# Both input projections of a two-layer decoder step: 1088 columns in three parts in place of four

## The chip, the core and the metric

The kernel runs on one core of a Trainium2 chip. The metric is the device time of one execution in microseconds (us); lower is better. The core has a matrix engine (TensorE, PE in the profile), a vector engine (VectorE, DVE), an activation engine (ScalarE, ACT), GpSimd (POOL), and SP, which issues most DMAs. A matmul multiplies a stationary operand of up to 128x128, which a weight load (PEld) brings into the array, with a moving operand that streams past it column by column, and adds into PSUM. PSUM has eight banks of 512 float32 values per partition; one matmul writes within one bank.

## The reference

One inference step of a latent attention layer followed by a gated linear recurrence layer, for a prompt of 1024 tokens and for 8 sequences of 8 new tokens, so 1088 rows in all. What matters here is the first product of each layer:

```python
h = rmsnorm(x, g) * (1 + scale[:, None, :]) + shift[:, None, :]   # per layer, prompt and sample
u = h @ w_in                             # layer 0: 1024 x 1856, layer 1: 1024 x 2048
q_a, kv_a, k_pe, z = jnp.split(u, ...)   # layer 0; z is used as silu(z)
xb, z = jnp.split(u, 2, axis=-1)         # layer 1; xb goes through a causal convolution of width 4
```

## The kernel before

The kernel is a row of stages. Behind each, `part_over` clears the semaphores and all engines meet at a barrier. Each stage has a hand-written program per engine; an engine executes its program in order, and semaphores tie the programs together.

`input_projection` runs twice, as "in0" (15 chunks) and "in1" (16 chunks). A chunk is 128 output features. Activations are kept transposed, features on partitions and the T = 1088 rows along the free dimension, so a chunk of u is a tile of 128 x 1088. The 1024 input features are KC = 8 steps of 128. To keep float32 accuracy, each operand is split into a high part in a reduced format and a low part, the remainder, and `split_matmul` (lines 78 to 82) forms three products: high x high (line 80), high weight x low x (line 81), low weight x high x (line 82). Each of its matmuls has a weight load of its own.

PE (`one`, lines 459 to 473): per chunk it waits for the chunk's two weight parts and, from the third chunk on, for u_out of two chunks earlier. Then for each of the 8 k-steps it goes through four parts q of TQ = 272 columns. Part q of chunk m goes to bank 4 * (m % 2) + q, so two chunks alternate between the two halves of PSUM. Only in chunk 0 it also waits, per k-step, for x_lo. The last matmul of a chunk raises u_done. Chunks from the third on run in a loop of two.

ACT: `split` (line 355) copies a chunk's weights into the high part once the chunk two earlier is done; `evacuate` (lines 357 to 360) copies a finished chunk from four banks into u_T with one instruction, through Silu for the gate chunks, and raises u_out. In the first eight chunks of "in1", `keep_conv` (line 364) stores the convolution's result. At the start of a stage ACT rounds x to x_hi, k-step by k-step (line 370).

DVE: `split` (line 403) forms the low part of the weights, line 413 that of x; in "in1" `conv` (lines 419 to 438) runs the convolution of chunks 0 to 7, after u_out.

SP: `load` (line 322) fetches 512 KB of weights per chunk into one of two buffers, once the split of the chunk two earlier is done. POOL scales the sample rows at the start of a stage and does nothing afterwards.

Of the kernel before, what the change touches and what calls it, by code (L numbers as in the profile page):

```python
# [19 lines left out]
ACT = mybir.ActivationFunctionType  # L20
AX = mybir.AxisListType
F32, F32R, BF16, I32 = mybir.dt.float32, mybir.dt.float32r, mybir.dt.bfloat16, mybir.dt.int32
ds = bass.ds
# [5 lines left out]
NS = NB * NTOK  # L29
T = NP + NS  # L30
TQ = T // 4
NT = 9
H, NOPE, ROPE, VD = 8, 128, 64, 128
QL, KVL = 512, 256
# [34 lines left out]
def quarters(region):  # L69

    return region[:, :, 0:TQ]

def rows4(ap):
    return ap.rearrange("p (a b) -> p a b", a=4)
# [194 lines left out]
def input_projection(nc, bank, io, k, name, layer, weights, xn_T, u_T, n_m, z_m, back, branch=None):  # L270
# [6 lines left out]
    with ExitStack() as ctx:  # L277
        sb = lambda n, shape, dt=F32: ctx.enter_context(nc.sbuf_tensor(f"{name}_{n}", shape, dt))
        sem = lambda n: k["semaphore"](f"{name}_{n}")
        x_hi, x_lo = sb("x_hi", [P, KC, T], F32R), sb("x_lo", [P, KC, T], F32R)  # L280
        w_raw = sb("w_raw", [P, 2, KC, P])
        w_hi, w_lo = sb("w_hi", [P, 2, KC, P], F32R), sb("w_lo", [P, 2, KC, P], F32R)
        w_in = [sem(f"w_in{b}") for b in range(2)]
        w_hi_done, w_lo_done, u_done, u_out = sem("w_hi_done"), sem("w_lo_done"), sem("u_done"), sem("u_out")
        h_prompt, h_sample, hi_done, lo_done, h_scaled = (sem(n) for n in ("h_prompt", "h_sample", "hi_done", "lo_done", "h_scaled"))
        shift, gs, feat = k["shift"], k["gs"], k["feat"]
        if branch:
# [23 lines left out]
        with nc.Block() as block:  # L311
# [37 lines left out]
            @block.scalar  # L349
            def _(act):  # L350
                def split(m, b, half, wait=True):
                    act.wait_ge(w_in[b], half * 16 + 16)
                    if wait:
                        act.wait_ge(u_done, m - 1)
                    act.activation(w_hi[:, b, :, :], w_raw[:, b, :, :], ACT.Copy).then_inc(w_hi_done, 1)  # L355

                def evacuate(m, b, z):
                    act.wait_ge(u_done, m + 1)
                    act.activation(rows4(u_T[:, ds(m, 1), :].rearrange("p o t -> p (o t)")),
                                   quarters(bank[:, 4 * b:4 * b + 4, :]), ACT.Silu if z else ACT.Copy).then_inc(u_out, 1)  # L360

                def keep_conv(m, b):
                    act.wait_ge(conv_own, m * CONV_OPS + CONV_OPS)
                    act.activation(u_T[:, ds(m, 1), :].rearrange("p o t -> p (o t)"), xc[:, b, :], ACT.Copy).then_inc(xc_kept, 1)

                split(0, 0, 0, False)
                for kc in range(KC):
                    act.wait_ge(h_prompt, kc + 1)
                    act.wait_ge(h_sample, kc + 1)
                    act.activation(x_hi[:, kc, :], xn_T[:, kc, :], ACT.Copy).then_inc(hi_done, 1)  # L370
                split(1, 1, 0, False)
                if branch:
                    act.wait_ge(hist_ps, 1)
                    act.activation(hist[:], bank[:, 7, 0:256].rearrange("p (c r) -> p c r", c=KC), ACT.Copy).then_inc(hist_sb, 1)
                    act.wait_ge(dve_rate, 2)
                    act.activation(t8[:, 1, :], t8[:, 0, :], ACT.Exp, scale=-1.0).then_inc(act_rate, 1)

                for first, end in spans:
                    with act.Fori(first, end) as i:
                        split(i * 2, 0, i)  # L380
                        evacuate(i * 2 - 2, 0, 2 * first - 2 >= z_m)
                        split(i * 2 + 1, 1, i)
                        evacuate(i * 2 - 1, 1, 2 * first - 1 >= z_m)
                        if branch and first == 1:
                            keep_conv((i - 1) * 2, 0)
                            keep_conv((i - 1) * 2 + 1, 1)
                if n_m % 2:
                    split(n_m - 1, 0, n_m // 2)
                for m in range(2 * (n_m // 2) - 2, n_m):
                    evacuate(m, m % 2, True)  # L390

            @block.vector
            def _(dve):
                def affine(kc):

                    dve.tensor_scalar(xn_T[:, kc, 0:NP], xn_T[:, kc, 0:NP], gs[:, layer, kc, 0:1], shift[:, layer, kc, 0:1],
                                      ALU.mult, ALU.add).then_inc(h_prompt, 1)

                def split(m, b, half, wait=True):
                    dve.wait_ge(w_hi_done, m + 1)  # L400
                    if wait:
                        dve.wait_ge(u_done, m - 1)
                    dve.tensor_tensor(w_lo[:, b, :, :], w_raw[:, b, :, :], w_hi[:, b, :, :].bitcast(F32), ALU.subtract  # L403
                                      ).then_inc(w_lo_done, 1)

                split(0, 0, 0, False)
                for kc in range(KC):
                    if kc == 0:
                        affine(0)
                    if kc + 1 < KC:  # L410
                        affine(kc + 1)
                    dve.wait_ge(hi_done, kc + 1)
                    dve.tensor_tensor(x_lo[:, kc, :], xn_T[:, kc, :], x_hi[:, kc, :].bitcast(F32), ALU.subtract).then_inc(lo_done, 1)  # L413
                split(1, 1, 0, False)
                if branch:
                    softplus_rate(dve, Chain(dve, dve_rate), feat, t8, branch["rate"], act_rate, branch["rate_done"])
                    dve.wait_ge(hist_sb, 1)

                def conv(ch, c):

                    own = Chain(dve, conv_own, ch * CONV_OPS)
                    x = u_T[:, ds(ch, 1), :].rearrange("p o t -> p (o t)")
                    out = xc[:, c, :]
                    out_s = out[:, NP:T].rearrange("p (b t) -> p b t", t=NTOK)
                    tap = lambda w: feat[:, ds(ch + (F_CW + 8 * w), 1)]
                    dve.wait_ge(u_out, ch + 1)
                    own.done(dve.tensor_copy(pad[:, :, 0:CW - 1], hist[:, ds(ch, 1), 0:24].rearrange("p o (b w) -> p (o b) w", w=CW - 1)))
                    own.done(dve.tensor_copy(pad[:, :, CW - 1:], x[:, NP:T].rearrange("p (b t) -> p b t", t=NTOK)))
                    own.done(dve.tensor_scalar(out, x, tap(CW - 1), feat[:, ds(ch + F_CB, 1)], ALU.mult, ALU.add))
                    for w in range(CW - 1):  # L430
                        n = CW - 1 - w
                        own.wait()
                        own.done(dve.scalar_tensor_tensor(out[:, n:NP], x[:, 0:NP - n], tap(w), out[:, n:NP], ALU.mult, ALU.add))
                        own.done(dve.scalar_tensor_tensor(out_s, pad[:, :, w:w + NTOK], tap(w), out_s, ALU.mult, ALU.add))
                    own.done(dve.tensor_copy(last[:, ds(ch, 1), 0:3].rearrange("p o w -> p (o w)"), x[:, NP - 3:NP]))
                    own.done(dve.tensor_copy(last[:, ds(ch, 1), 3:27].rearrange("p o (b w) -> p (o b) w", w=3), pad[:, :, NTOK:NTOK + 3]))
                    own.wait()
                    assert own.n == CONV_OPS

                for first, end in spans:  # L440
                    with dve.Fori(first, end) as i:
                        for b in range(2):
                            split(i * 2 + b, b, i)
                            if branch and first == 1:
                                conv(i * 2 + (b - 2), b)
                        if branch and first == 1:
                            dve.wait_ge(xc_kept, i * 2)
                if n_m % 2:
                    split(n_m - 1, 0, n_m // 2)

            @block.tensor
            def _(pe):
# [6 lines left out]
                def one(m, b, half, first=False):  # L459
                    if branch and first and m == 1:  # L460
                        pe.wait_ge(hist_sb, 1)
                    pe.wait_ge(w_hi_done, m + 1)
                    pe.wait_ge(w_lo_done, m + 1)
                    if not first:
                        pe.wait_ge(u_out, m - 1)
                    for kc in range(KC):
                        if first and m == 0:
                            pe.wait_ge(lo_done, kc + 1)
                        for q in range(4):
                            rows = slice(TQ * q, TQ * q + TQ)  # L470
                            mm = split_matmul(pe, bank[:, 4 * b + q, 0:TQ], w_hi[:, b, kc, :], w_lo[:, b, kc, :],
                                              x_hi[:, kc, rows], x_lo[:, kc, rows], kc == 0, kc == KC - 1)
                    mm.then_inc(u_done, 1)

# [1413 lines left out]
```

## Time and profile before

| | |
|---|---|
| median of three runs | 1651.73 us (1650.97 to 1655.79) |
| profiled execution | 1653.92 us, span 1652.1 us |
| mean granted TensorE clock | 0.917 |
| PE busy | 1407.8 us, 85% of the span |
| DVE, ACT, POOL busy | 44%, 32%, 11% |
| matmuls of the two projections | 2976, about 290 ns each |

```text
span 1652.1 us, 25746 instructions
## 1 busy us (share of the span) xinstructions
PE 1407.8 (85%) x10571; PEld 1123.3 (68%) x10571; DVE 729.0 (44%) x1001; ACT 522.6 (32%) x741; POOL 181.8 (11%) x164
## 2 busy tenths in 40 slices
PE   3669999759999998979999999799599997910897
PEld 1249999648788787864555555478499997910685
DVE  1142010344426242548878876222275302369432
ACT  3412121223424243432222222334332322471432
POOL 0010000000000000003323320012200000054121
PEclk7759999869999999998999999899799998965899
DMA  9921110021001012317888773443211111000421
GB/s 321 377 73 52 39 49 14 27 66 33 1 25 32 25 32 76 113 48 279 309 319 284 308 310 139 124 157 121 61 52 38 40 36 51 0 0 0 169 102 63
DMA packets 102799, 180.38 MB, mean 109 GB/s; under 512 B 14757, under 2 KB 68907, under 8 KB 94538
## 3 DMA queue, kind: packets, MB, share of 16 engines
q1 hardware_dynamic: 88906, 95.50, 18.2%
q0 software_dynamic: 13824, 83.89, 13.3%
q8 instruction: 51, 0.84, 0.2%
q14 instruction: 18, 0.15, 0.0%
HBM read 162.10 MB, written 14.65 MB: 107 GB/s over the span
## 5 line engine op out<-in xcount | busy, mean ns | idle before, releaser
L80 PE MATMUL bank<-in_x_hi,in_w_hi 128*128 128x272 f32 x992 | 289.9, 292 | 19.5 <-DVE in_x_lo L413 19.4
L82 PE MATMUL bank<-in_x_hi,in_w_lo 128*128 128x272 f32 x992 | 288.9, 291 | 0.0
L81 PE MATMUL bank<-in_x_lo,in_w_hi 128*128 128x272 f32 x992 | 287.5, 290 | 0.0
L80 PEld LDWEIGHTS bank<-in_x_hi,in_w_hi 128*128 128x128 f32 x992 | 188.7, 190 | 20.1 <-issue 19.5
L81 PEld LDWEIGHTS bank<-in_x_lo,in_w_hi 128*128 128x128 f32 x992 | 189.0, 191 | 0.0
L82 PEld LDWEIGHTS bank<-in_x_hi,in_w_lo 128*128 128x128 f32 x992 | 188.5, 190 | 0.0
L1217 PE MATMUL bank<-u_T,q_rows 32*64 32x512 f32 x2560 | 145.7, 604 | 0.0
L403 DVE TENSOR_TENSOR in_w_lo<-in_w_raw,in_w_hi 128x1024 fp32r<-128x1024 f32 x31 | 38.0, 1225 | 239.5 <-ACT in_w_hi L355 239.4
L80 PE MATMUL bank<-out_w_hi,out_g_hi 128*128 128x512 f32 (+1 forms) x288 | 115.2, 400 | 10.8 <-DVE out_w_lo L1458 10.8
L846 PE MATMUL bank<-u_T,ckv_page 128*128 128x272 f32 (+1 forms) x512 | 119.3, 393 | 3.1 <-DVE q_lo L775 3.1
L81 PE MATMUL bank<-out_w_lo,out_g_hi 128*128 128x512 f32 (+1 forms) x288 | 114.0, 396 | 0.0
L82 PE MATMUL bank<-out_w_hi,out_g_lo 128*128 128x512 f32 (+1 forms) x288 | 113.7, 395 | 0.0
L846 PEld LDWEIGHTS bank<-u_T,ckv_page 128*128 128x128 f32 x512 | 97.6, 192 | 22.9 <-DVE q_lo L775 4.8
L355 ACT ACTIVATE in_w_hi<-in_w_raw 128x1024 fp32r<-128x1024 f32 x31 | 32.8, 1059 | 245.0 <-PE bank L82 203.4
L1217 PEld LDWEIGHTS bank<-u_T,q_rows 32*64 32x64 f32 x2560 | 55.6, 135 | 78.7 <-issue 78.7
L1123 DVE STREAM_TRANSPOSE u_T<-ckv_pages 128x1024 f32<-128x1024 f32 x80 | 92.4, 1212 | 8.6 <-PE bank L1217 8.6
L1092 ACT ACTIVATE u_T<-bank 128x512 f32<-128x512 f32 x64 | 34.8, 595 | 189.4 <-PE bank L1227 189.4
L971 POOL DMA_INDIRECT u_T<-in_cache_kpe,page_parts x32 | 30.1, 942 | 545.3 <-DMA g_mid<-u_T 533.9
L917 PE MATMUL bank<-p_T,v_all 128*128 128x256 f32 (+1 forms) x320 | 70.0, 366 | 7.5 <-ACT p_T L758 7.5
L80 PEld LDWEIGHTS bank<-out_w_hi,out_g_hi 128*128 128x128 f32 (+1 forms) x288 | 53.3, 185 | 27.3 <-issue 7.8
L758 ACT ACTIVATE p_T<-bank 128x512 f32<-128x512 f32 (+2 forms) x96 | 43.6, 489 | 87.5 <-PE bank L904 87.5
L1240 PE MATMUL bank<-ckv_pages,u_T 128*64 128x256 f32 x640 | 71.3, 381 | 0.0
(256 smaller groups left out, 2396.6 us busy)
## 6 DMA issues: line engine op xcount, KB each, us to landing
u_T<-in_w_ada SPq DMA_DIRECT2D x12, 2048.0 KB, 15.1
in_w_raw<-in_r_w_in SPq DMA_DIRECT2D x16, 512.0 KB, 3.8
in_w_raw<-in_a_w_in SPq DMA_DIRECT2D x15, 512.0 KB, 4.0
x_tiles<-in_x_prompt SPq DMA_DIRECT2D x8, 512.0 KB, 10.0
g_mid<-u_T SPq DMA_DIRECT2D x4, 1024.0 KB, 4.0
out_w_raw<-in_a_w_o SPq DMA_DIRECT2D x8, 512.0 KB, 6.0
u_T<-g_mid SPq DMA_DIRECT2D x8, 512.0 KB, 5.6
out_x_in<-in_x_prompt SPq DMA_DIRECT2D x8, 512.0 KB, 4.5
```

The source lines that it names most:

```text
L80: pe.matmul(out, w_hi, x_hi, start=start, stop=False)
L81: pe.matmul(out, w_hi, x_lo, start=False, stop=False)
L82: return pe.matmul(out, w_lo, x_hi, start=False, stop=stop)
L355: act.activation(w_hi[:, b, :, :], w_raw[:, b, :, :], ACT.Copy).then_inc(w_hi_done, 1)
L403: dve.tensor_tensor(w_lo[:, b, :, :], w_raw[:, b, :, :], w_hi[:, b, :, :].bitcast(F32), ALU.subtract).then_inc(w_lo_done, 1)
L758: act.activation(p_T[:, 4 * g:4 * g + n, slot:slot + P], bank[:, 4 + gi % 2, 0:P * n].rearrange("p (j q) -> p j q", q=P), ACT.Copy).then_i ...
L846: mm = pe.matmul(r[:, q, 0:cols], weights(c), x[:, c, cols * q:cols * q + cols], start=(c == 0), stop=(c == nch - 1))
L917: mm = pe.matmul(bank[:, 6 + bp % 2, q], v_all[:, j, v], p_T[:, j, q], start=(j == 0), stop=(j == top))
L1092: act.activation(probT(q), bank[:, PT_BANK + q % 2, :], ACT.Copy).then_inc(pt_sb, 1)
L1123: dve.transpose(k_T(n, s).rearrange("p (j e) -> p j e", e=ROPE), src).then_inc(kt_set[s], 1)
L1217: mm = pe.matmul(bank[half, r, :], qr[rows, pr % 2, cb, half], keys, start=(cp == 0 and hb == 0), stop=(cp == CPS - 1 and hb == 1), tile_p ...
L1240: mm = pe.matmul(out[half, :], probT(q)[:, P * j + HALF * s:P * j + HALF * s + HALF], pages(x)[:, s, 4 * q + j, :], start=(q == 0 and j == ...
```

## The change

A constant TT = 364 is added. PE goes through three parts of 364, 364 and 360 columns, in banks 4 * b, 4 * b + 1 and 4 * b + 2. ACT evacuates a chunk with two instructions, first the two parts of 364 and then the part of 360; the first raises a new semaphore u_part, the second u_out. PE and the convolution on DVE wait for both. Weights, splits, loads and the order of the chunks stay.

```diff
+TT = 364
@@ input_projection
                 def evacuate(m, b, z):
                     act.wait_ge(u_done, m + 1)
-                    act.activation(rows4(u_T[:, ds(m, 1), :].rearrange("p o t -> p (o t)")),
-                                   quarters(bank[:, 4 * b:4 * b + 4, :]), ACT.Silu if z else ACT.Copy).then_inc(u_out, 1)
+                    u = u_T[:, ds(m, 1), :].rearrange("p o t -> p (o t)")
+                    act.activation(u[:, 0:2 * TT].rearrange("p (a b) -> p a b", a=2), bank[:, 4 * b:4 * b + 2, 0:TT],
+                                   ACT.Silu if z else ACT.Copy).then_inc(u_part, 1)
+                    act.activation(u[:, 2 * TT:T], bank[:, 4 * b + 2, 0:T - 2 * TT], ACT.Silu if z else ACT.Copy).then_inc(u_out, 1)
...
+                    dve.wait_ge(u_part, ch + 1)
                     dve.wait_ge(u_out, ch + 1)
...
                     if not first:
+                        pe.wait_ge(u_part, m - 1)
                         pe.wait_ge(u_out, m - 1)
...
-                        for q in range(4):
-                            rows = slice(TQ * q, TQ * q + TQ)
-                            mm = split_matmul(pe, bank[:, 4 * b + q, 0:TQ], w_hi[:, b, kc, :], w_lo[:, b, kc, :],
+                        for q in range(3):
+                            rows = slice(TT * q, min(TT * q + TT, T))
+                            mm = split_matmul(pe, bank[:, 4 * b + q, 0:rows.stop - rows.start], w_hi[:, b, kc, :], w_lo[:, b, kc, :],
                                               x_hi[:, kc, rows], x_lo[:, kc, rows], kc == 0, kc == KC - 1)
```

## Rows read from the trace of the kernel before

**Rows 1.** Page, busy us (share of the span) and instructions of each engine.

```profile
PE 1407.8 (85%) x10571; PEld 1123.3 (68%) x10571; DVE 729.0 (44%) x1001; ACT 522.6 (32%) x741; POOL 181.8 (11%) x164
```

**Rows 2.** Page, costliest groups: count, busy us, mean ns, idle before and its releaser.

```profile
L80 PE MATMUL bank<-in_x_hi,in_w_hi 128*128 128x272 f32 x992 | 289.9, 292 | 19.5 <-DVE in_x_lo L413 19.4
L82 PE MATMUL bank<-in_x_hi,in_w_lo 128*128 128x272 f32 x992 | 288.9, 291 | 0.0
```

**Rows 3.** Stretches: us, busy (count) of PE, PEld, DVE, ACT, POOL, clock, DMA, GB/s.

```profile
118.00:123.00 5.00, 4.75 (x21) 4.78 (x22) 5.00 (x7) 2.50 (x3) 0.00 (x0) 0.50 0.10 28
133.00:302.00 169.00, 169.00 (x1343) 169.00 (x1342) 15.93 (x13) 30.12 (x29) 0.00 (x0) 1.00 0.14 38
1193.50:1198.20 4.70, 4.53 (x20) 4.56 (x21) 4.70 (x7) 2.29 (x3) 0.00 (x0) 0.50 0.05 13
1208.20:1390.00 181.80, 181.80 (x1442) 181.59 (x1440) 65.68 (x123) 45.96 (x43) 0.00 (x0) 1.00 0.13 38
```

**Rows 4.** Waits of PE in 118 to 303 and 1192 to 1391: total, times, longest.

```profile
PE bank L80 <- DVE in_x_lo L413: 12.4, 1, 12.4
...
PE bank L80 <- DVE in_x_lo L413: 7.0, 1, 7.0
```

**Rows 5.** Timeline, ACT, end of first stage: start, us, instruction, [idle before <-releaser].

```profile
290.43 1.08 ACT L359 ACTIVATE u_T<-bank 128x1088 f32<-128x1088 f32 x1 [10.02 <-PE bank L82]
302.54 1.08 ACT L359 ACTIVATE u_T<-bank 128x1088 f32<-128x1088 f32 x1 [11.02 <-PE bank L82]
304.37 2.02 ACT L542 ACTIVATE squares<-u_T 128x2176 f32<-128x2176 f32 x1 [0.75 <-PEq L1761]
```

**Rows 6.** Timeline, PE, output projection of layer 0: first and tenth of ten matmuls.

```profile
1094.07 0.39 PE L80 MATMUL bank<-out_w_hi,out_g_hi 128*128 128x512 f32 x1
...
1096.11 0.39 PE L80 MATMUL bank<-out_w_hi,out_g_hi 128*128 128x512 f32 x1
```

**Rows 7.** Timeline, PE, attention scores: four steps of 512 columns, four of 384.

```profile
504.86 0.39 PE L81 MATMUL bank<-k_lo,q_hi 128*128 128x512 f32 x1
...
505.78 0.34 PE L80 MATMUL bank<-k_hi,q_hi 128*128 128x384 f32 x1
...
506.48 0.34 PE L890 MATMUL bank<-kpe_ll,q_stack 128*128 128x384 f32 x1
```

**Rows 8.** Timeline, PE, gate products of layer 1: first and last of 51.

```profile
1417.74 0.29 PE L82 MATMUL bank<-xc_hi,g_w_lo 128*128 128x272 f32 x1
...
1423.99 0.29 PE L81 MATMUL bank<-xc_lo,g_w_hi 128*128 128x272 f32 x1
```

**Rows 9.** Timeline, PE, start of second stage at clock 0.50: 17 steps.

```profile
1194.03 0.43 PE L81 MATMUL bank<-in_x_lo,in_w_hi 128*128 128x272 f32 x1
...
1197.88 0.43 PE L80 MATMUL bank<-in_x_hi,in_w_hi 128*128 128x272 f32 x1
```

**Rows 10.** Timeline, PE, k-step 6 of chunk 0 in either stage.

```profile
129.72 0.39 PE L80 MATMUL bank<-in_x_hi,in_w_hi 128*128 128x272 f32 x1
129.95 0.28 PE L81 MATMUL bank<-in_x_lo,in_w_hi 128*128 128x272 f32 x1
...
1204.73 0.29 PE L82 MATMUL bank<-in_x_hi,in_w_lo 128*128 128x272 f32 x1
1205.13 0.39 PE L80 MATMUL bank<-in_x_hi,in_w_hi 128*128 128x272 f32 x1
```

**Rows 11.** Timeline, ACT, copies of PSUM with fewer columns, after the first stage.

```profile
347.57 0.43 ACT L554 ACTIVATE rows_out<-bank 64x320 f32<-64x320 f32 x1 [1.08 <-DMA out<-rows_out]
359.74 0.60 ACT L724 ACTIVATE ckv_page<-bank 128x512 f32<-128x512 f32 x1 [6.96 <-PE bank L854]
```

**Rows 12.** Timeline, ACT and DVE, chunks with convolution in the second stage.

```profile
1232.67 1.06 ACT L355 ACTIVATE in_w_hi<-in_w_raw 128x1024 fp32r<-128x1024 f32 x1 [2.31 <-PE bank L82]
1233.63 1.06 ACT L359 ACTIVATE u_T<-bank 128x1088 f32 x1
...
1233.85 1.23 DVE L403 TENSOR_TENSOR in_w_lo<-in_w_raw,in_w_hi 128x1024 fp32r<-128x1024 f32 x1 [4.73 <-ACT in_w_hi L355]
```

More of the change, by code:

```diff
@@ L283, in input_projection @@
         w_in = [sem(f"w_in{b}") for b in range(2)]
-        w_hi_done, w_lo_done, u_done, u_out = sem("w_hi_done"), sem("w_lo_done"), sem("u_done"), sem("u_out")
+        w_hi_done, w_lo_done, u_done, u_out, u_part = sem("w_hi_done"), sem("w_lo_done"), sem("u_done"), sem("u_out"), sem("u_part")
         h_prompt, h_sample, hi_done, lo_done, h_scaled = (sem(n) for n in ("h_prompt", "h_sample", "hi_done", "lo_done", "h_scaled"))
```

## The prediction

> **What bounds the kernel now.** I began with the busy shares: TensorE (PE) holds 85% of the span, no other engine half of it [rows 1]. The costliest groups say where: three of 992 matmuls each, lines 80, 81 and 82, reading in_x_hi and in_w_hi or their low parts, 128x272 [rows 2] (the first and the last of the three stand there). These are the two input projections, 2976 matmuls, each with its own weight load. The table of stretches then gives the state of both stages [rows 3]: from 133 to 302 us and from 1208.2 to 1390 us PE is busy all the time, at granted clock 1.00, with 1343 and 1442 matmuls, while DVE is busy 36% of the second stretch and less of the first, and ACT a quarter at most. The waits confirm it: in either stage PE waits for another engine long enough to be listed just once, at the start, for the first x_lo [rows 4]. So the end of each stage is set by how fast PE starts one matmul after another, and the busy time of a matmul (about 290 ns) is not that figure, because neighbours overlap. The rest of the kernel follows each stage: all engines meet at a barrier behind it, and the next stage's first work is ACT's at 304.37, 0.75 us after the last evacuation [rows 5].
>
> **The pace of a matmul.** ACT's evacuation starts when a chunk's last matmul is done. From 290.43 to 302.54 one whole chunk of 96 matmuls passed: 12.11 us, 126.1 ns each [rows 5]; the second stage's 1442 in 181.8 us give the same [rows 3]. For other column counts at clock 1.00 I read start to start: 512 columns in the output projection, same three products, nine steps in 2.04 us, 226.7 ns [rows 6]; 384 columns in the attention scores, four steps in 0.70 us, 175 ns [rows 7]; 272 columns in the gate products, 50 steps in 6.25 us, 125.0 ns [rows 8]. Between 272 and 512 columns, 240 more columns cost 100.6 ns, 0.419 ns a column, close to one column per cycle of the 2.4 GHz level (0.4167). Taking 0.4167, what is left per matmul whatever its columns is 126.1 - 113.3 = 12.8 ns here, 13.3 at 512, 15.0 at 384, 11.7 in the gates. At half clock (1.2 GHz) 17 steps take 3.85 us, 226.5 ns, which is 272 columns with nothing left over [rows 9]; there fewer matmuls save nothing.
>
> **The change, part by part.**
>
> *Three parts in place of four.* The columns stay 1088; per chunk, k-step and product one matmul and one weight load go. Now a group of four costs 4 x 126.1 = 504.4 ns. Afterwards it is 1088 x 0.4167 = 453.3 ns of columns and three fixed costs, for 364 columns a size that no row shows. The bounds: a straight line through 272 and the 384 columns of the scores gives 364 columns 166.3 ns and 360 columns 164.5, a group of 497.1, saving 7.3; the gates' 11.7 gives 488.4, saving 16.0. I take 13.3, from the 512 rows: 493.2, saving 11. The reason against 384, though it is the nearer count: in that stage 512 columns also take longer, four steps from 504.86 to 505.78 in 0.92 us, 230 ns against 226.7 [rows 7], so that stage adds some 3 ns of its own.
>
> *How many groups save.* There are 24 per chunk. In chunk 0 of each stage the first 20 or so matmuls run at clock 0.50 [rows 3], and PE then catches up with the splitting of x: both stages show it waiting for x_lo of k-step 6, at 129.72 and at 1205.13, there with a step of 0.40 us in place of 0.126 [rows 10]. What is saved before that point becomes a longer wait. So k-steps 6 and 7 of chunk 0 count, 6 groups, with 14 full chunks in the first stage and 15 in the second: 2 x 6 + 29 x 24 = 708 groups. 708 x 11 ns = 7.8 us; by the bounds 5.2 and 11.3.
>
> *Two evacuations in place of one.* ACT now takes 1.06 to 1.08 us for 1088 columns. 512 columns take 0.60 and 320 take 0.43 [rows 11], 0.89 ns a column and 0.15 fixed, so 728 take 0.80 and 360 take 0.47, and as successive instructions overlap by about 0.1 (the split of 1232.67 lasts 1.06, the next starts 0.96 later [rows 12]) the pair ends about 0.1 later than now. In a chunk this is hidden: ACT waits 2.3 us for PE even in the busiest part of the second stage [rows 12], and 10.0 us before the evacuation at 290.43 [rows 5]; without that cover it would be 29 x 0.1 = 2.9 us. The banks are wanted again only a chunk later. Only each stage's last evacuation is on the path: 2 x 0.1 = 0.2 us lost.
>
> *The wait on u_part.* ACT does the two in order, so u_part is raised before u_out, and the second wait ends last. On DVE the convolution of the chunk is queued behind it and ACT's copy of xc behind that; DVE idles 4.7 us per chunk there [rows 12]. On PE a whole chunk of matmuls is queued behind, but what is awaited was ready ten microseconds earlier, and three such waits per chunk already cost nothing: no idle time in 169 us [rows 3]. I count zero. A wait that shows costs a refill, 0.1 us by the step after 129.72 (0.23 in place of 0.126), up to the 0.27 lost at 1205.13 [rows 10]; on 29 chunk heads 2.9 to 7.8 us.
>
> *No other queue.* SP's weight loads wait for the split of a chunk two earlier, as now, and no transfer moves relative to its stage. A chunk becomes 12.11 - 24 x 0.011 = 11.84 us, which DVE and ACT keep up with.
>
> **Sum:** -7.8 + 0.2 = -7.6 us. The profiled execution took 1653.92 us around a span of 1652.1, so it would take 1646.3. It lies 2.2 above the median of the three runs, 1651.73; against that median I forecast **1644.1 us**, 1640.6 to 1646.7 by the bounds alone. A measurement of this kernel can tell about 0.3%, 5 us, from no change.
>
> **The rivals.**
>
> *The fixed cost is mostly no cost per matmul.* If most of the 12.8 ns came with the columns, or with moving to another bank, a longer part would pay it too. If only 2.5 ns of it went with each matmul, 708 x 2.5 = 1.8 us would be saved: 1650.1 us, within 0.3%. For it: the gate products, six matmuls to a bank in place of three, have 1.1 ns less. Against it: 512 columns pay 13.3, barely more than 272 [rows 5, 6]. The Trainium skill gives this very figure: TensorE: Matmul & The Clock Gate, section "Wait — 56ns, not 53.3ns?", puts the fixed part of a warm back-to-back matmul at about 2.5 ns and none at the cold clock. The trace agrees on the cold clock (226.5 ns [rows 9]) and differs on the warm one (12.8 and 13.3).
>
> *The waits at the chunk heads show.* With four waits and fewer matmuls queued per chunk PE's queue might no longer hide them: 2.9 to 7.8 us, up to the whole gain, so 1647 to 1652. Against it: idle 0.0 with three.
>
> *Slower: the new parts begin at bad addresses.* Parts now start every 1088 bytes, a multiple of 64; the new ones at 1456 and 2912, which are not. If reading fetched whole blocks of 64 bytes, the three parts would stream 368, 384 and 368 columns, 13.3 ns more per group: 2.3 lost in place of 11 saved, 1651.73 + 1.6 + 0.2 = 1653.5 us. It turns to a loss where the fixed part of the new matmuls exceeds (504.4 - 453.3) / 3 = 17.0 ns on average, and past 0.3% at 19.2. No moving operand of the three-product rows starts off such a bound, so nothing in the profile speaks for it. SBUF — State Buffer of the Trainium skill, section "Specifications (TRN2)", states lines of 16 bytes, of which 1456 is 91 whole ones; no run here has shown it either way.
>
> **How the numbers follow.** Forecast 0.74, the fixed cost that is none 0.11, visible waits 0.07, bad addresses 0.08. The three runs of the kernel before span 4.8 us by themselves, which comes on top of the bounds; the range 1639.5 to 1650 holds the forecast and most of the two cases that eat part of the gain. Faster by over 0.3% needs 5 us: nearly all of the forecast and a little of the waits, 0.75. Slower by over 0.3% is the worse half of the bad addresses, 0.04. The rest is 0.21.
>
> **What would show it.** In the profile after: 744 matmuls on each of lines 80 to 82 for in_x_hi and its partners; between evacuations of the last two chunks about 11.84 us (12.1: the first rival; over 12.11: the addresses); steps of 165.0 ns at 364 columns and 163.3 at 360, and equal extra on all three parts (more on the second and third alone: the addresses); PE without idle time through chunk heads; two evacuations that end 1.2 us after the chunk; both stages about 3.8 us shorter, and the stages between as long as before. The forecast is wrong if the fixed part of a 364-column matmul is far from 13.3 ns, or if stages that the change doesn't touch move by more than a few us.

## The result, and the profile after

The changed kernel took 1649.55 us (median of 12 runs, 1645.53 to 1651.89) beside 1653.01 us before (12 runs): ratio 0.9976, 95% interval 0.9965 to 0.9987, about 4 us less. Two later comparisons, on chips 2 and 0, gave 0.9961 (0.9946 to 0.9976) and 0.9960 (0.9947 to 0.9973), about 6.5 us less each. The prediction said 7.6 us less. So the direction and the mechanism hold, the forecast was too large, and the first comparison alone shows half of it. The forecast time, 1644.1 us, was counted from a median of three runs, 1651.73 us, which lies 1.3 us below that of the twelve.

The page of the changed kernel, costliest groups (count, busy us, mean ns, idle before):

```profile
L81 PE MATMUL bank<-in_x_hi,in_w_hi 128*128 128x364 f32 x744 | 246.7, 332 | 19.2 <-DVE in_x_lo L416 19.2
L83 PE MATMUL bank<-in_x_hi,in_w_lo 128*128 128x364 f32 x744 | 245.7, 330 | 0.0
```

These answer to [rows 2]: 744 in place of 992, as predicted, each some 40 ns longer (a third of the 744 have 360 columns; lines 80 to 82 are 81 to 83 now). 3 x 744 x 330 ns against 3 x 992 x 291 would be 130 us less; the durations overlap, and the span says 2.1.

The table of stretches, columns as in [rows 3]:

```profile
118.00:123.00 5.00, 4.39 (x15) 4.43 (x16) 5.00 (x7) 2.36 (x3) 0.00 (x0) 0.50 0.18 53
123.00:125.00 2.00, 2.00 (x9) 2.00 (x9) 2.00 (x4) 1.11 (x2) 0.00 (x0) 0.58 0.00 0
133.00:300.00 167.00, 167.00 (x1012) 166.71 (x1010) 15.93 (x13) 30.93 (x43) 0.00 (x0) 1.00 0.14 38
...
1208.20:1387.00 178.80, 178.80 (x1083) 178.54 (x1081) 66.37 (x123) 46.84 (x58) 0.00 (x0) 1.00 0.13 38
```

PE is still busy without a gap at clock 1.00 in both stages, and DVE and ACT are as far from it as before. The waits of PE, one per stage, are those of [rows 4]:

```profile
PE bank L81 <- DVE in_x_lo L416: 12.3, 1, 12.3
...
PE bank L81 <- DVE in_x_lo L416: 6.9, 1, 6.9
```

ACT at the end of the first stage, the counterpart of [rows 5]:

```profile
288.15 0.78 ACT L361 ACTIVATE u_T<-bank 128x728 f32<-128x728 f32 x1 [9.75 <-PE bank L83]
288.82 0.47 ACT L363 ACTIVATE u_T<-bank 128x360 f32<-128x360 f32 x1
300.04 0.78 ACT L361 ACTIVATE u_T<-bank 128x728 f32<-128x728 f32 x1 [10.75 <-PE bank L83]
300.71 0.46 ACT L363 ACTIVATE u_T<-bank 128x360 f32<-128x360 f32 x1
301.94 5.73 ACT L547 ACTIVATE squares<-u_T 128x2176 f32<-128x2176 f32 x2 [0.76 <-PEq L1766]
```

A chunk passes in 11.89 us, where it was 12.11. From the first evacuation after the last chunk to the next stage's work it is 1.90 us, before 1.83: the second evacuation costs 0.07.

For a finer pace I take the first matmul of a chunk and the one ten chunks later, in the second stage, first of the kernel before and then of the changed one:

```profile
1220.36 0.29 PE L80 MATMUL bank<-in_x_hi,in_w_hi 128*128 128x272 f32 x1
...
1341.43 0.29 PE L80 MATMUL bank<-in_x_hi,in_w_hi 128*128 128x272 f32 x1
```

```profile
1220.37 0.33 PE L81 MATMUL bank<-in_x_hi,in_w_hi 128*128 128x364 f32 x1
...
1339.30 0.33 PE L81 MATMUL bank<-in_x_hi,in_w_hi 128*128 128x364 f32 x1
```

121.07 and 118.93 us: 12.107 and 11.893 us per chunk, 0.214 less. With 29 full chunks the pace gives 6.2 us. Per matmul it is 126.1 and 165.2 ns, of which 12.8 and 14.1 ns lie above 0.4167 ns a column. The predicted chunk was 11.84.

Where the first comparison's other 2 us are: the first and the last matmul of either stage, before and after, give the length of the stages.

```profile
118.25 0.57 PE L80 MATMUL bank<-in_x_hi,in_w_hi 128*128 128x272 f32 x1 [12.35 <-DVE in_x_lo L413]
...
302.21 0.29 PE L82 MATMUL bank<-in_x_hi,in_w_lo 128*128 128x272 f32 x1
...
1193.67 0.56 PE L80 MATMUL bank<-in_x_hi,in_w_hi 128*128 128x272 f32 x1 [7.01 <-DVE in_x_lo L413]
...
1389.73 0.29 PE L82 MATMUL bank<-in_x_hi,in_w_lo 128*128 128x272 f32 x1
```

```profile
118.61 0.64 PE L81 MATMUL bank<-in_x_hi,in_w_hi 128*128 128x364 f32 x1 [12.31 <-DVE in_x_lo L416]
...
299.67 0.33 PE L83 MATMUL bank<-in_x_hi,in_w_lo 128*128 128x360 f32 x1
...
1193.69 0.64 PE L81 MATMUL bank<-in_x_hi,in_w_hi 128*128 128x364 f32 x1 [6.94 <-DVE in_x_lo L416]
...
1386.71 0.33 PE L83 MATMUL bank<-in_x_hi,in_w_lo 128*128 128x360 f32 x1
```

Together 183.96 + 196.06 = 380.0 us before and 181.06 + 193.02 = 374.1 after: 5.9 us less, 2.9 in the first stage and 3.0 in the second, where 3.8 each were predicted. (In chunk 0 the full clock came later in this execution: from 123 to 125 us the granted clock was 0.58, where it was 0.98 before. From its first matmul to that of chunk 1, chunk 0 took 0.14 and 0.20 us longer than before in the two stages.) The rest of the span, in which nothing was changed, was 1272.1 us before and 1275.9 after. That rest is what the experiments had to explain.

### The profile page after: what moved, and what is told of

The parts are those of the page before. It is cut to its first block and busy times, and to the rows that moved or that the text cites. A ratio compares the mean times of both kernels' runs of the same rounds, so it can differ in the third digit from the quotient of the medians.

```text
span 1650.0 us, 24348 instructions
## 1 busy us (share of the span) xinstructions
PE 1404.6 (85%) x9827; PEld 1117.7 (68%) x9827; DVE 729.3 (44%) x1001; ACT 524.7 (32%) x772; POOL 182.0 (11%) x164
## 5 line engine op out<-in xcount | busy, mean ns | idle before, releaser
L81 PE MATMUL bank<-in_x_hi,in_w_hi 128*128 128x364 f32 x744 | 246.7, 332 | 19.2 <-DVE in_x_lo L416 19.2
L83 PE MATMUL bank<-in_x_hi,in_w_lo 128*128 128x364 f32 x744 | 245.7, 330 | 0.0
L82 PE MATMUL bank<-in_x_lo,in_w_hi 128*128 128x364 f32 x744 | 245.0, 329 | 0.0
L81 PEld LDWEIGHTS bank<-in_x_hi,in_w_hi 128*128 128x128 f32 x744 | 141.6, 190 | 19.4 <-issue 19.4
L82 PEld LDWEIGHTS bank<-in_x_lo,in_w_hi 128*128 128x128 f32 x744 | 141.5, 190 | 0.0
L83 PEld LDWEIGHTS bank<-in_x_hi,in_w_lo 128*128 128x128 f32 x744 | 141.4, 190 | 0.0
L1128 DVE STREAM_TRANSPOSE u_T<-ckv_pages 128x1024 f32<-128x1024 f32 x80 | 92.4, 1212 | 8.6 <-PE bank L1222 8.6
L1388 POOL TENSOR_TENSOR out_x_new<-out_x_new,out_x_in 128x1024 f32<-128x1024 f32 (+1 forms) x18 | 43.0, 2387 | 258.9 <-DVE out_x_new L1475 258.9
```

Source lines behind the costliest of these rows:

```text
L81: pe.matmul(out, w_hi, x_hi, start=start, stop=False)
L82: pe.matmul(out, w_hi, x_lo, start=False, stop=False)
L83: return pe.matmul(out, w_lo, x_hi, start=False, stop=stop)
L1128: dve.transpose(k_T(n, s).rearrange("p (j e) -> p j e", e=ROPE), src).then_inc(kt_set[s], 1)
L1388: pool.tensor_tensor(x_new[0:n, b, :], x_new[0:n, b, :], x_in[0:n, b, :], ALU.add).then_inc(added, 1)
```

## The experiments

The theory after the result: the gain is that of the pace, 6.2 us less 0.1 or 0.2; the fixed part of a matmul (its step to the next start less 0.4167 ns a column; the expectations call it the extra) is 14.1 ns and not 13.3 at these sizes; and what was missing outside the stages is spread between runs. The rivals: the two evacuations and the new waits cost about 2 us; parts that start off a 64-byte bound cost time; moves between banks cost time; a part of the gain is really lost elsewhere. The chunk times in the expectations were read from ACT's rows and are 0.006 us above those from PE's; the steps between them are the same.

**The handshake alone.** Four parts of 272 with two evacuations of two banks each, and both new waits:

```diff
-                    act.activation(u[:, 0:2 * TT].rearrange("p (a b) -> p a b", a=2), bank[:, 4 * b:4 * b + 2, 0:TT],
+                    act.activation(u[:, 0:2 * TQ].rearrange("p (a b) -> p a b", a=2), bank[:, 4 * b:4 * b + 2, 0:TQ],
...
-                        for q in range(3):
-                            rows = slice(TT * q, min(TT * q + TT, T))
+                        for q in range(4):
+                            rows = slice(TQ * q, TQ * q + TQ)
```

> Four parts of 272 columns as before, with the change's two evacuations per chunk and both of its new waits. If the two evacuations and the waits are hidden, as the prediction says: a chunk stays at 12.11 us, PE has no idle time at chunk heads, and the time is that of before, 0 to +0.4 us. If they cost what is missing of the gain (about 2 us between the 6.2 us that the pace of the matmuls gives and the 4 us that the times show): +1.5 to +3 us, with gaps over 0.2 us at chunk heads or a longer end of either stage.

Ratio 1.0002 (0.9991 to 1.0012). Ten chunks took 121.06 us, 12.106 each as far as these rows tell, and the stretch from 1212 to 1390 us is without idle time on PE:

```profile
1223.13 0.29 PE L81 MATMUL bank<-in_x_hi,in_w_hi 128*128 128x272 f32 x1
...
1344.19 0.29 PE L81 MATMUL bank<-in_x_hi,in_w_hi 128*128 128x272 f32 x1
```

```profile
1212.00:1390.00 178.00, 178.00 (x1414) 178.00 (x1413) 65.55 (x118) 46.07 (x58) 0.00 (x0) 1.00 0.13 38
```

From chunk 1 on every k-step took 1513 or 1514 ns from its first matmul to that of the next, those at the heads of chunks too; in the changed kernel's own trace it is 1486 or 1487 ns. So the waits and the second evacuation are hidden, as predicted, and the rival "visible waits" falls.

**Starts on and off a 64-byte bound.** Parts of 384, 384 and 320 (on), and four parts of 274, 274, 274 and 266 (off):

```diff
-TT = 364
+TT = 384
```

> Three parts as in the change, of 384, 384 and 320 columns, so that each starts at a multiple of 64 bytes (1536 and 2944). If the extra of a new matmul (14.1 ns on average in the change, 12.8 at 272) comes from the starts at 1456 and 2912 bytes: the extra falls to 12.8 to 13.3 ns, a chunk takes 11.80 to 11.84 us, and the time is 2 us below that of the change. If it grows with the columns of a matmul and not with the start: the extra stays about 14 ns, a chunk at 11.88 to 11.90 us, and the time is that of the change within 1 us.

> Four parts, of 274, 274, 274 and 266 columns, the later three starting at 1096, 2192 and 3288 bytes, none a multiple of 64; evacuated in two instructions, with the change's waits. If starts off a 64-byte bound cost about a nanosecond per matmul: a chunk takes 12.2 us or more. If not: 12.11 us as with four parts of 272.

The first, then the second, ten chunks apart:

```profile
1217.54 0.34 PE L81 MATMUL bank<-in_x_hi,in_w_hi 128*128 128x384 f32 x1
...
1337.54 0.34 PE L81 MATMUL bank<-in_x_hi,in_w_hi 128*128 128x384 f32 x1
```

```profile
1222.35 0.29 PE L81 MATMUL bank<-in_x_hi,in_w_hi 128*128 128x274 f32 x1
...
1343.95 0.29 PE L81 MATMUL bank<-in_x_hi,in_w_hi 128*128 128x274 f32 x1
```

12.000 us, worse than the changed kernel's 11.893 although every part starts on a bound; 12.160 us off the bounds, against 12.107, between the two values expected. Neither expectation of the first was met. Starting on a bound does not by itself bring anything. In both runs the sizes changed with the starts, so they leave a smaller part of the address open; but the parts of 352, 352 and 384 below all start on a bound and still have 14.1 ns, so the address alone is not what made 14.1 out of 13.3. The ratio with 384 columns was 0.9974 (0.9965 to 0.9983), 4.3 us less, where the pace gives 3.1.

**Fewer moves between banks.** The kernel before, and then the changed one, with the k-steps inside the parts from chunk 1 on:

```diff
-                    for kc in range(KC):
...
+                        order = [(kc, q) for q in range(4) for kc in range(KC)]
+                    for kc, q in order:
...
-                        for q in range(4):
```

> The kernel before with one thing changed: from chunk 1 on, all 24 matmuls of a part follow one another (parts outside, k-steps inside), so PE moves to another PSUM bank 4 times per chunk and not 32 times. Chunk 0 keeps its order. The number of matmuls and columns is that of before. If the extra of 12.8 ns belongs to a matmul and its weight load: 12.11 us per chunk, the time of before. If part of it belongs to the move to another bank (the gate products, with six matmuls to a bank in place of three, have 11.7 ns, which would be 6.6 ns per move): about 124.2 ns per matmul, 11.92 us per chunk, 5.5 us faster than before.

> The changed kernel with the order of the bank-run experiment: from chunk 1 on all 24 matmuls of a part follow one another. With four parts that order took 0.55 ns off each matmul (12.06 us per chunk against 12.11). If the two gains add: 11.86 us per chunk, 1.2 us below the changed kernel. If the order was what made the parts of 364 cost 14.1 ns in place of 13.3: 11.80 us or less. No gain on the pace (11.90): the order matters only with four parts.

With four parts 12.053 us per chunk, ratio 0.9985 (0.9973 to 0.9997): 0.054 us less per chunk, where 0.19 was expected if the moves were what the gate products save. With three parts ten chunks took 119.77 us, 11.977 each, 0.084 more than the changed kernel, ratio 0.9977 (0.9966 to 0.9987); none of the three cases named for it came. So fewer moves between banks saved a little with four parts and came with a loss with three: no fixed price per move fits both, and the two gains don't add.

**What decides between 13.3 and 14.1 or more.** Equal parts that overlap by four columns; 352, 352 and 384; 384 first; 368, 368 and 352; and the products outside of the parts:

```diff
-                            rows = slice(TT * q, min(TT * q + TT, T))
+                            start = min(TT * q, T - TT)
+                            rows = slice(start, start + TT)
```

> Three parts of 364 columns each; the third starts at column 724, four columns early, so that 4 columns are computed twice (the second copy is dropped). 1092 columns per group in place of 1088. If the surplus over 13.3 ns comes from parts of unequal size: 165.0 ns per matmul, 11.88 us per chunk in spite of the 4 extra columns. If it comes with 364 columns as such: 14.1 ns of extra, 165.8 ns, 11.94 us.

> Parts of 352, 352 and 384 columns, all starting at multiples of 64 bytes; the parts of 384, 384 and 320 took 12.006 us per chunk against 11.899 with 364, 364 and 360. If the extra depends on how unequal the parts are: between the two, 11.93 to 11.98 us. If it rises with the columns above some 360 (384 columns had 17.9 ns on average, 320 had 10.7): one long part in place of two, about 11.90 us. If only the mean size counts: 11.90 us and 14.1 ns on all three.

> Parts of 384, 352 and 352 columns: the sizes of the run with 352, 352 and 384, the long one first, evacuated last. The order of the parts within a k-step is the same cycle, only chunk boundaries differ. If the extra is a property of the cycle of sizes: 11.899 us as there. If it depends on where in the k-step the long part stands or on where the parts start (1536 and 2944 bytes, the starts that went with 12.006 us): 11.95 to 12.01 us.

> Parts of 368, 368 and 352 columns. The chunks of all kernels so far lie on a grid: 11.899, 12.006, 12.059, 12.113, 12.166 us are 0.0535 us apart or twice that, which is 6.7 ns per k-step, 16 columns at the 2.4 GHz level. If the pace moves in such steps: 11.84 (13.3 ns per matmul, as the prediction took it), 11.90 or 11.95 us, within 0.005. If the extra is a smooth function of the columns: anything between, near 11.90.

```diff
-                        for q in range(3):
-                            mm = split_matmul(...)
+                        for n, (w, x) in enumerate(((w_hi, x_hi), (w_hi, x_lo), (w_lo, x_hi))):
+                            for q in range(3):
+                                mm = pe.matmul(bank[:, 4 * b + q, 0:rows.stop - rows.start], w[:, b, kc, :], x[:, kc, rows], ...)
```

> The parts of the change (364, 364, 360), with the order of a k-step's nine matmuls changed: for each of the three products the three parts, so that three matmuls in a row have the same weights (each still has its own weight load) and each goes to another bank than the one before. If the fixed 13.3 ns belong to taking up new weights that differ: less than 11.8 us per chunk. If they belong to each matmul with its weight load: 11.84 to 11.95 us on the grid of 0.053 us. If moves between banks cost time (four parts gained 0.054 us per chunk from fewer moves): 11.95 us or more.

Equal parts: 12.000 us, above both values expected, so the surplus is not there because sizes differ. 352, 352, 384 and 384, 352, 352: both 11.893, the same as the change, though the sizes and the starts differ. Products outside: 12.000, ratio 0.9984 (0.9975 to 0.9993), so three matmuls in a row with the same weights did not make the k-step shorter. But in that order PE also goes to another bank with every matmul, and 12.000 is in the range expected if such moves cost; the run can't tell a saving that a cost hides from no saving. And 368, 368, 352, ten chunks:

```profile
1215.79 0.33 PE L81 MATMUL bank<-in_x_hi,in_w_hi 128*128 128x368 f32 x1
...
1334.19 0.33 PE L81 MATMUL bank<-in_x_hi,in_w_hi 128*128 128x368 f32 x1
```

118.40 us, 11.840 each: the predicted chunk, with 13.3 ns per matmul, and one of the three values named beforehand for a pace that moves in steps. Side by side, a k-step being an eighth of a chunk:

| parts | us per chunk | k-step in units of 6.667 ns | above 0.4167 ns a column, per matmul |
|---|---|---|---|
| 4: 274, 274, 274, 266 | 12.160 | 228 | 13.3 |
| 4 of 272 (before; handshake alone) | 12.107 | 227 | 12.8 |
| 4 of 272, k-steps inside | 12.053 | 226 | 12.2 |
| 384, 384, 320 | 12.000 | 225 | 15.6 |
| 364, 364, 360, products outside | 12.000 | 225 | 15.6 |
| 364, 364, 364 with overlap (1092 columns) | 12.000 | 225 | 15.0 |
| 364, 364, 360, k-steps inside | 11.977 | 224.6 | 15.2 |
| 364, 364, 360 (the change) | 11.893 | 223 | 14.1 |
| 352, 352, 384; 384, 352, 352 | 11.893 | 223 | 14.1 |
| 368, 368, 352 | 11.840 | 222 | 13.3 |

Wherever the k-step is the repeating pattern, it takes a whole number of units of 6.667 ns, the time of 16 columns at 2.4 GHz. 1088 columns in three products are 204 units, and two units per matmul (13.3 ns) would be 228 with four parts and 222 with three. Four of 272 happened to be one below that, the change came out one above it.

**Is a part of the gain lost elsewhere?** The changed kernel again, twice, and the one with 368 columns timed beside the second:

> The changed kernel once more, for its time and for the pace in a second profile. If the pace of the matmuls (6.2 us less in 29 chunks) is all that counts, and what was missing in the first comparison was the spread of the runs: -5.0 to -6.2 us against before. If about 2 us are really lost outside the two stages: -3.5 to -4.5 us again. A chunk at 11.90 us either way.

> The changed kernel a third time, beside the one with 368 columns and the same runs of before. The first comparison gave a ratio of 0.9976, the second 0.9961. If the pace is all: 0.9964 (-6.0 us). If a part is lost outside the stages: 0.9970 to 0.9976.

> Parts of 368, 368 and 352 columns, now timed. Its chunk takes 11.846 us (13.3 ns of extra per matmul, the value of the prediction), 0.053 us less than the changed kernel's and 0.267 less than that of before. If the end of the kernel follows the pace: 29 x 0.267 - 0.2 = -7.5 us against before, 1.5 us below the changed kernel. If some 1 to 2 us of such a gain are lost outside the stages: -5.5 to -6.5 us.

Ratios 0.9961 and 0.9960 for the changed kernel; 0.9945 (0.9930 to 0.9960) with 368 columns, 9 us less, where the pace gives 7.7. Both intervals of the changed kernel hold what its pace gives, but they don't exclude a loss of 1 us elsewhere by themselves; the profiles tell more.

The chunks took 11.893 and 11.840 us again, and the stages of the changed kernel were 373.7 and 373.9 us long, as in the first profile. The rest of the span was 1270.7 and 1268.7 us in those two, and over all 15 profiles of this case between 1267.6 and 1275.9, although no kernel changes anything there. With four parts (four profiles) it was 1273.0 us on average, with three (eleven) 1271.6, so three parts lose nothing there that these profiles show. The first profile of the changed kernel is the top of the band. The rest goes with the mean granted clock: in the five profiles at 0.914 to 0.916 it was 1271.9 to 1275.9 us, in the four at 0.920 or 0.921 it was 1267.6 to 1271.2. Span and clock of the changed kernel's first and third profile are

```profile
core 0: 1650.0 us, clock 0.914
```

```profile
core 0: 1642.6 us, clock 0.920
```

At two levels of 0.5 and 1, 0.914 means 17.2% of the span at half clock, 284 us, and 0.920 means 263 us; in the first profile only some 12 us of it lie inside the two stages. Over the 31 runs of the changed kernel the mean is 1648.1 us, over the 47 of the kernel before that went with them 1653.9: 5.8 us less, beside 6.1 from the pace less the evacuations. The 12 runs of the changed kernel in the first comparison have a mean of 1649.4 us at a mean clock of 0.917, the 19 later ones 1647.2 us at 0.919. So the missing 2 us did not come back, and they went with more time at half clock, mostly outside the two stages. That is a connection and not a cause that was tested: why one execution has 20 us more at half clock than another, and whether the chip has a part in it, was not settled.

## Why the prediction was right and where it was wrong

- **Where the time is:** right. PE's pace set both stages; the two evacuations cost 0.07 and 0.05 us, predicted 0.1 each; the waits cost nothing; nothing else in the stages became late.
- **The first step that failed** is the value 13.3 ns for the fixed part of the new matmuls, "from the 512 rows", against 12.8 in the old ones. It measured 14.1. Predicted was a saving of 11 ns per group, 33 per k-step, five units; it was four, 26.7 ns. 29 x 8 x 26.7 ns = 6.2 us in place of 7.8. The bound on that side, from the 384 columns of the attention scores, saved 7.3 ns per group and did cover it. The choice within the bounds was argued from stages with other patterns; they could not tell, since the fixed part isn't a smooth function of the columns: 384 columns alone have 13.3 ns beside parts of 352, and parts of 384, 384 and 320 have 15.6 on average. Nor was the extra equal on all three parts, which was one of the prediction's signs: by the starts in the changed kernel it was 15.0, 12.5 and 14.7 ns. What makes it 14.1 on average is open. This step is 1.6 of the 3.6 us that the first comparison lacked.
- **The second step that failed**, in the first comparison alone, is the rest of the kernel, "the stages between as long as before", put at nothing. In the two profiles that rest took 1272.1 us before and 1275.9 after, 3.8 more; over the 12 runs it is about the other 2 us. It does not show as an effect of the change: over the 31 and 47 runs the difference is 5.8 us beside 6.1 from the stages. That the rest moved against the change in the first comparison was bad luck as far as the runs tell; the prediction had named such a move as a sign of being wrong.
- **The count of groups** (708) was near where the clock rose early: in the second profile of the changed kernel chunk 0 was 0.04 us shorter than before in either stage, predicted some 0.07. In both stages of the first profile, and in one of the third, the full clock came later, and chunk 0 was 0.14 to 0.20 us longer. That the clock could rise at another time than before was no term of the sum.
- **The spread** was in the text as a width of the range (4.8 us over three runs), and the range held the time. But the chance of 0.75 for more than 0.3% was too high for a gain of 7.6 us beside it: three comparisons of a gain of about 6 us gave 4, 6.5 and 6.5 us, and one of them is below the 5 us that 0.3% is. That the range held the time of the first is owed to that width; by the bounds of the matmuls alone it ended at 1646.7 us.
- **The rivals.** "The fixed cost is mostly no cost per matmul" is wrong: each matmul that went, with its weight load, saved 26.7 / 3 = 8.9 ns, not 2.5. (No run takes away the one without the other.) The fixed part at clock 1.00 was 12.2 to 15.6 ns in the two stages, where each matmul has a weight load of its own. TensorE: Matmul & The Clock Gate of the Trainium skill, section "Wait — 56ns, not 53.3ns?", puts it at about 2.5 ns for warm back-to-back matmuls; the trace differs, and the measurement decides. "Visible waits" fell with the handshake run. "Bad addresses" would have shown in a chunk of over 12.11 us; it took 11.89, and the loss from 17.0 ns on was never near: the worst of all orders and sizes was 15.6.

## What to carry to other kernels

Where matmuls follow one another without a gap, price one by the starts of a long stretch of its neighbours, not by its duration: here a removed matmul was worth 8.9 ns while its row says 290. Such a price, taken over from other sizes or another order, held here to one or two nanoseconds only, and 0.8 ns of it were a fifth of this gain; when parts can be cut freely, try a few cuts, since 368, 368, 352 beats 364, 364, 360 by the very unit that was missing. And where the expected gain is two or three times the spread of a single run, compare the changed stage itself, which repeated to 0.4 us here, rather than one set of totals.

## What the runs showed that was not expected

- The k-step's time is quantised: 222, 223, 225, 227 and 228 units of 6.667 ns, the chunks from the third on exact to about a thousandth of a microsecond, in both stages and in every profile of the same kernel. Of the two orders whose pattern runs over a whole part (k-steps inside), the one with four parts took 226 units, the one with three lay between, at 224.6. What sets the number of units beyond or below two per matmul is open: neither addresses, nor equal sizes, nor moves between banks explain it alone, and repeated weights did not lower it in the one order tried.
- Within a k-step the starts are not even. In the changed kernel the three matmuls of 360 columns step by about 167, 159 and 168 ns, and the sum is still a whole number of units:

```profile
1373.00 0.33 PE L81 MATMUL bank<-in_x_hi,in_w_hi 128*128 128x360 f32 x1
1373.17 0.32 PE L82 MATMUL bank<-in_x_lo,in_w_hi 128*128 128x360 f32 x1
1373.33 0.33 PE L83 MATMUL bank<-in_x_hi,in_w_lo 128*128 128x360 f32 x1
1373.50 0.33 PE L81 MATMUL bank<-in_x_hi,in_w_hi 128*128 128x364 f32 x1
```

- The first and the third profile of the changed kernel differ by 7 us of span outside the two stages, more than the whole change brings, and by about 20 us of time at half clock.
